# Second expert block: norm, router and expert choice moved into the attention loop; combination of a tile placed ahead of the norm of the tile before it

**Profiler page.** One profiled execution on the slowest core, in us unless ns is written; L12 is line 12 of the kernel. 1 busy time (PEld: TensorE's weight loads), 2 busy tenths in 40 slices (PEclk: granted clock), 3 DMA queues, 4 the chain that ended last, 5 costly groups with the idle time before them and its releaser, 6 DMA issues. The chain is left out here.

```text
span 2573.2 us, 30307 instructions
## 1 busy us (share of the span) xinstructions
PE 2283.8 (89%) x10346; PEld 1692.6 (66%) x10346; DVE 2059.3 (80%) x2555; ACT 1485.7 (58%) x1915; POOL 385.2 (15%) x326
## 2 busy tenths in 40 slices
PE   7999597699999999489999899999759999999990
PEld 3444286588888888365445567777557888888870
DVE  5999854799999998546998689894278999999875
ACT  2454551688888888315323345444217888888862
POOL 0888500100000000200231001000000000000002
PEclk9999798799999999799998889999869999999995
DMA  9200011999999999550002000000079999999975
GB/s 312 83 1 0 11 42 45 369 399 399 400 399 401 400 401 400 196 203 1 1 9 90 17 25 22 21 9 9 28 278 333 399 401 399 401 400 402 400 288 204
DMA packets 230372, 553.07 MB, mean 215 GB/s; under 512 B 15417, under 2 KB 31873, under 8 KB 230048
## 3 DMA queue, kind: packets, MB, share of 16 engines
q1 hardware_dynamic: 211120, 499.61, 51.7%
q0 software_dynamic: 13824, 50.34, 5.2%
q10 hardware_dynamic: 5344, 2.03, 0.3%
HBM read 497.42 MB, written 58.20 MB: 216 GB/s over the span
## 5 line engine op out<-in xcount | busy, mean ns | idle before, releaser
L2574 DVE TENSOR_TENSOR m_ring_low<-ring,m_hw 128x1024 fp32r<-128x1024 f32 x384 | 456.1, 1223 | 39.5 <-ACT m_hw L2241 36.7
L1892 DVE TENSOR_TENSOR m_ring_low<-ring,m_hw 128x1024 fp32r<-128x1024 f32 x384 | 455.6, 1223 | 39.3 <-ACT m_hw L1626 36.9
L1626 ACT ACTIVATE m_hw<-ring 128x1024 fp32r<-128x1024 f32 x384 | 399.1, 1059 | 96.9 <-PE ps L93 75.8
L2241 ACT ACTIVATE m_hw<-ring 128x1024 fp32r<-128x1024 f32 x384 | 399.3, 1059 | 90.7 <-PE ps L93 74.1
L91 PE MATMUL ps<-m_hw,m_xhl 128*128 128x512 f32 x1024 | 411.8, 402 | 8.4 <-DVE m_xhl L2590 4.2
L93 PE MATMUL ps<-m_hw,m_xhl 128*128 128x512 f32 x1024 | 406.2, 397 | 0.0
L92 PE MATMUL ps<-m_ring_low,m_xhl 128*128 128x512 f32 x1024 | 405.3, 396 | 0.0
L463 PE MATMUL ps<-c_hnT,ring 128*128 128x512 f32 x512 | 223.7, 597 | 6.0 <-DMA ring<-in_conv_w_in_dram 4.7
L91 PEld LDWEIGHTS ps<-m_hw,m_xhl 128*128 128x128 f32 x1024 | 193.9, 189 | 52.4 <-DVE m_xhl L2590 4.8
L93 PEld LDWEIGHTS ps<-m_hw,m_xhl 128*128 128x128 f32 x1024 | 193.9, 189 | 45.9
L92 PEld LDWEIGHTS ps<-m_ring_low,m_xhl 128*128 128x128 f32 x1024 | 194.1, 190 | 43.6
(11 more groups left out here) (345 smaller groups left out, 3578.3 us busy)
## 6 DMA issues: line engine op xcount, KB each, us to landing
ring<-in_moe_w_gate_dram SPq DMA_DIRECT2D x64, 2048.0 KB, 16.7
ring<-in_moe_w_up_dram SPq DMA_DIRECT2D x64, 2048.0 KB, 16.9
ring<-in_moe_w_down_dram SPq DMA_DIRECT2D x64, 2048.0 KB, 15.8
y_dram<-m_y SPq DMA_DIRECT2D x32, 512.0 KB, 14.1
y_dram<-m_hr SPq DMA_DIRECT2D x32, 512.0 KB, 14.3
ring<-in_conv_w_in_dram SPq DMA_DIRECT2D x16, 512.0 KB, 7.4
ring<-in_attn_w_in_dram SPq DMA_DIRECT2D x4, 2048.0 KB, 25.8
y_dram<-in_x_dram SPq DMA_DIRECT2D x15, 512.0 KB, 20.2
```

What stands on the lines that cost most here:

```text
L1626: act.activation(hw[:, at % AHEAD, :], src, ACT.Copy).then_inc(high, 1)
L1892: dve.tensor_tensor(lowp(u, q), raw(u, q), hw[:, at % AHEAD, :].bitcast(F32), ALU.subtract).then_inc(low, 1)
L2241: act.activation(hw[:, at % AHEAD, :], src, ACT.Copy).then_inc(high, 1)
L2574: dve.tensor_tensor(lowp(u, q), raw(u, q), hw[:, at % AHEAD, :].bitcast(F32), ALU.subtract).then_inc(low, 1)
```

**Timings so far.**

| what | us |
|---|---|
| median of 3 runs (2573.71 to 2581.74) | 2575.17 |
| the profiled execution's own time | 2575.01 |
| its span | 2573.2 |
| TensorE busy | 2283.8 (89%) |
| VectorE busy | 2059.3 (80%) |
| ScalarE busy | 1485.7 (58%) |
| mean granted TensorE clock | 0.938 of full |
| block 1's front, one tile, eight transposes (L2347 x8) / sixteen router products (L2358 x16) | 0.90 / 1.71 |
| ScalarE's table load ahead of block 1's square root (L2227) | 1.28 |
| block 1's combination and final norm, one tile | 5.64 |

**Computes.**

```python
h = x
for i in range(DEPTH):                       # DEPTH = 2
    hn = rms_norm(h, mix_norm_g[i])
    mix = conformer_conv(hn, ...) if i == 0 else dsa_attention(hn, ...)
    h = h + mix
    h = h + hierarchical_moe(rms_norm(h, ffn_norm_g[i]), ...)
return rms_norm(h, final_norm_g)

def hierarchical_moe(t, ...):                # 4 groups of 8 experts, D_EXPERT = 512
    g_logits = t @ w_group + b_group
    e_logits = t @ w_router + b_router       # of the best group only
    # best group, the two best experts in it, their weights top_w
    # tokens sorted into blocks of 128 rows of one expert each
    # each block: silu(xb @ w_gate[e]) * (xb @ w_up[e]) @ w_down[e]
    # y[token] += weight * row
```

**Modification.** The second expert block calls `moe_block` instead of `moe_old`, which is deleted. The attention loop gets nine more steps. For a finished tile, at fixed steps of the next one, it does mean, root, norm (with a store of the normed rows to DRAM), transposes, a copy of these by ScalarE and eight router products; the expert choice for all tiles comes at the end of the attention stage. The router's weights, biases and gains are loaded by SyncE early in the loop, into space that is free by then. The plan that spreads the search rounds over the steps counts the new work.

```diff
-        SQ_LAG = 5
+        SQ_LAG, MEAN_LAG, ROOT_LAG, NORM_LAG, TURN_LAG, ROUTE_LAG = 5, 6, 7, 8, 10, 12
+        END = NS + ROUTE_LAG + 1
...
-            return 51 * (s // H + 1) + 10 + (1500 if s >= H and s % H == WO_LAG else 0)
+            return 51 * (s // H + 1) + 10 + {WO_LAG: 1500, TURN_LAG: 104, ROUTE_LAG: 187}.get(s % H if s >= H else None, 0)
...
-            return 15 * (s // H + 1) + 20 + (145 if s >= H and s % H == 0 else 0) + (122 if s >= H and s % H == WO_LAG else 0)
+            return 15 * (s // H + 1) + 20 + {0: 145, WO_LAG: 122, MEAN_LAG: 25, NORM_LAG: 150, ROUTE_LAG: 20}.get(s % H if s >= H else None, 0)
...
+            def store(i):
+                sp.wait_ge(f_ready, i + 1)
+                sp.dma_start(g.hr_dram[1][i * P:(i + 1) * P, :], f_hr).then_inc(f_stored, 16)
...
+            pool.wait_ge(qk_used, qk_no[("wo", T - 1)] + 1)
+            front_constants(pool, fr, fr_made)
...
-            for s in range(NS + SQ_LAG + 1):
+            for s in range(END):
...
+                if finished(s, TURN_LAG) is not None:
+                    if finished(s, TURN_LAG) >= 1:
+                        act.wait_ge(qk_done, qk_no[("rt", finished(s, TURN_LAG) - 1)] + 1)
+                    copy_turned(("hn", finished(s, TURN_LAG)), f_hnT)
                 if s + 2 < NS:
                     exps(s + 2)
+                i = finished(s, ROOT_LAG)
+                if i is not None:
+                    act.wait_ge(f_meaned, i + 1)
+                    act.activation(rms[:, i:i + 1], ssum[:, i:i + 1], ACT.Sqrt).then_inc(f_rooted, 1)
...
-                if s >= H and s < NS - H and s % H == SQ_LAG + 2:
+                if s >= H and s < NS - H and s % H == SQ_LAG:
                     q_to_high(s // H + 1)
...
+            def route(i):
+                no = qk_no[("rt", i)]
+                pe.wait_ge(qk_used, no - 1)
+                pe.wait_ge(t_copied, t_no[("hn", i)] + 1)
+                for k in range(KT):
+                    last = pe.matmul(ps[:, 2 * (no % 2), 0:NR], f_hnT[:, k, :], f_wr[:, k, :], start=(k == 0), stop=(k == KT - 1))
+                last.then_inc(qk_done, 1)
...
+                if i is not None:
+                    pe.wait_ge(f_ready, i + 1)
+                    turn(("hn", i), f_hr, KT)
...
+            def norm(i):
+                dve.wait_ge(f_rooted, i + 1)
+                chain(dve.reciprocal(rinv[:, i:i + 1], rms[:, i:i + 1]))
...
+                    dve.wait_ge(f_stored, 16 * i)
+                    dve.wait_ge(p_turned, t_no[("hn", i - 1)] + 1)
+                dve.scalar_tensor_tensor(f_hr, h[:, i, :], rinv[:, i:i + 1], f_gains, ALU.mult, ALU.mult).then_inc(f_ready, 1)
...
+            dve.wait_ge(qk_used, qk_no[("rt", T - 1)] + 1)
+            dve.wait_ge(fr_made, FRONT_CONSTANTS)
+            choose_experts(dve, fr, f_lg, f_rbias, 0, T, chain, chosen)
...
-        moe_old(nc, g, 1, True)
+        moe_block(nc, g, 1, True)
```

More of the change, by code:

```diff
@@ L142, with choose_experts @@
 FRONT_CONSTANTS = 10
-def choose_experts(dve, fr, logits, t0, t1, chain, chosen):
+def choose_experts(dve, fr, logits, bias, t0, t1, chain, chosen):
     n = t1 - t0
@@ L163, in first_best @@
         chain(dve.tensor_reduce(pbest, hit, AX.X, ALU.max))
-    chain(dve.tensor_tensor(lg, logits, fr.rbias.unsqueeze(1).to_broadcast([P, n, NR]), ALU.add))
+    chain(dve.tensor_tensor(lg, logits, bias.unsqueeze(1).to_broadcast([P, n, NR]), ALU.add))
     first_best(gl, gmax, gt, gp, NG)
@@ L646, in choose @@
                 dve.wait_ge(fr_made, FRONT_CONSTANTS)
-                choose_experts(dve, fr, logits[:, t0:t1, :], t0, t1, chain, chosen)
+                choose_experts(dve, fr, logits[:, t0:t1, :], fr.rbias, t0, t1, chain, chosen)
             for i in range(T):
@@ L694, in sem @@
             return g.semaphore(nc, "a_" + name)
-        h, ring, ps, ident, vecs = g.h, g.ring, g.ps, g.ident, g.vecs
+        h, ring, ps, ident, vecs, fr = g.h, g.ring, g.ps, g.ident, g.vecs, g.front
         gcol = vecs[:, V_MIX + KT:V_MIX + 2 * KT]
@@ L737, in attention_block @@
         score = sb("score", [P, offs[T] - offs[2]])
+        f_hr = ring[:, KT * S:KT * S + D]
+        f_hnT = ring[:, KT * S + D:KT * S + 2 * D].rearrange("p (k c) -> p k c", k=KT)
+        f_gains = score[:, 0:D]
+        f_wr = w_ki[:, :, :].rearrange("p k n -> p (k n)")[:, 0:KT * NR].rearrange("p (k n) -> p k n", k=KT)
+        f_rbias = tmp[:, 0, 0:NR]
+        f_lg = kiwi[:, :, :].rearrange("p t n -> p (t n)")[:, 0:T * NR].rearrange("p (t n) -> p t n", t=T)
         tok_hl = nc.alloc_sbuf_tensor_at("a_tok_hl", [P, 2, IH, 2, HD], F32R, offset=nc.sbuf_base - 4 * (offs[T] - offs[2] - 4 * T * HD))
@@ L772, in attention_block @@
         p_turned = sem("p_turned"); t_copied = sem("t_copied"); pv_done = sem("pv_done")
+        route_loaded = sem("route_loaded"); f_meaned = sem("f_meaned"); f_rooted = sem("f_rooted"); f_ready = sem("f_ready"); f_stored = sem("f_stored")
+        fr_made = sem("fr_made"); chosen = sem("chosen")
         o_ready = sem("o_ready"); resid_loaded = [sem(f"resid_loaded{n}") for n in range(2)]
@@ L792, in attention_block, with finished @@
         WO_LAG = 3
-        SQ_LAG = 5
+        SQ_LAG, MEAN_LAG, ROOT_LAG, NORM_LAG, TURN_LAG, ROUTE_LAG = 5, 6, 7, 8, 10, 12
+        END = NS + ROUTE_LAG + 1
+        def finished(s, lag):
+            return s // H - 1 if s >= H and s % H == lag else None
         qk_order, t_order = [("qk", 0), ("qk", 1)], []
-        for s in range(NS + WO_LAG + 1):
+        for s in range(END):
             if s + 2 < NS:
@@ L803, in attention_block @@
                 qk_order.append(("wo", s // H - 1))
+            if finished(s, TURN_LAG) is not None:
+                t_order.append(("hn", finished(s, TURN_LAG)))
+            if finished(s, ROUTE_LAG) is not None:
+                qk_order.append(("rt", finished(s, ROUTE_LAG)))
         qk_no = {u: n for n, u in enumerate(qk_order)}
@@ L875, in _ @@
                 sp.dma_start(resid[i % 2], h_dram[i * P:(i + 1) * P, :]).then_inc(resid_loaded[i % 2], 16)
+                if i == 1:
+                    sp.wait_ge(qk_used, 1)
+                    sp.dma_start(f_wr[:, :, 0:NG], g.dram["moe_w_group"][1].rearrange("(k p) n -> p k n", p=P)).then_inc(route_loaded, 16)
+                    sp.dma_start(f_wr[:, :, NG:NR], g.dram["moe_w_router"][1].rearrange("(k p) n -> p k n", p=P)).then_inc(route_loaded, 16)
+                    sp.dma_start(f_gains, g.dram["ffn_norm_g"][1].partition_broadcast(P)).then_inc(route_loaded, 16)
+                    sp.dma_start(f_rbias[:, 0:NG], g.dram["moe_b_group"][1].partition_broadcast(P)).then_inc(route_loaded, 16)
+                    sp.dma_start(f_rbias[:, NG:NR], g.dram["moe_b_router"][1].partition_broadcast(P)).then_inc(route_loaded, 16)
                 if i >= 2:
                     shift(i)
+                    store(i - 2)
+            store(T - 2)
+            store(T - 1)
+            sp.wait_ge(f_stored, 16 * T)
         @block.gpsimd
@@ L1249, in _ @@
                     output(s // H - 1)
+                i = finished(s, TURN_LAG)
+                if i is not None:
+                    pe.wait_ge(f_ready, i + 1)
+                    turn(("hn", i), f_hr, KT)
+                i = finished(s, ROUTE_LAG)
+                if i is not None:
+                    if i == 0:
+                        pe.wait_ge(route_loaded, 16 * 5)
+                    route(i)
         @block.vector
@@ L1392, in _, with mean, logits @@
             masked(1)
-            for s in range(NS + WO_LAG + 1):
+            def mean(i):
+                dve.wait_ge(squared, i + 1)
+                dve.tensor_scalar(ssum[:, i:i + 1], ssum[:, i:i + 1], 1.0 / D, EPS, ALU.mult, ALU.add).then_inc(f_meaned, 1)
+            def norm(i):
+                dve.wait_ge(f_rooted, i + 1)
+                chain(dve.reciprocal(rinv[:, i:i + 1], rms[:, i:i + 1]))
+                if i == 0:
+                    dve.wait_ge(route_loaded, 16 * 5)
+                else:
+                    dve.wait_ge(f_stored, 16 * i)
+                    dve.wait_ge(p_turned, t_no[("hn", i - 1)] + 1)
+                dve.scalar_tensor_tensor(f_hr, h[:, i, :], rinv[:, i:i + 1], f_gains, ALU.mult, ALU.mult).then_inc(f_ready, 1)
+            def logits(i):
+                no = qk_no[("rt", i)]
+                dve.wait_ge(qk_done, no + 1)
+                dve.tensor_copy(f_lg[:, i, :], ps[:, 2 * (no % 2), 0:NR]).then_inc(qk_used, 1)
+            for s in range(END):
                 if s >= H and s % H == 0:
@@ L1409, in _ @@
                     output(s // H - 1)
+                if finished(s, MEAN_LAG) is not None:
+                    mean(finished(s, MEAN_LAG))
+                if finished(s, NORM_LAG) is not None:
+                    norm(finished(s, NORM_LAG))
+                if finished(s, ROUTE_LAG) is not None:
+                    logits(finished(s, ROUTE_LAG))
+            dve.wait_ge(qk_used, qk_no[("rt", T - 1)] + 1)
```

(2 more changed lines are left out.)

556 lines of the change are left out of this document (removed).

**Effect.** Change in run time: -0.27%.

The changed kernel takes 2570.35 us (median of 20 runs) against 2575.86 for the kernel before (20 runs on the same chip): ratio 0.9973, 95% interval 0.9963 to 0.9984. By the medians that is 5.5 us faster, by the ratio (which is not that of the two medians) about 7, where 20 were forecast, and outside the forecast range of 2543 to 2568. The profiled execution took 2570.48 us, with a span of 2568.7; that of the kernel before took 2575.01, so both are near their medians.

What follows compares the result with a forecast made beforehand. Bound by TensorE and VectorE in the attention loop, a serial chain at the hand-over, and VectorE in the final combination. 2575.2 - 27.5 - 9.5 + 17 = 2555 us, likely between 2543 and 2568.

Steps and rivals of the forecast that it cites:

- The hand-over: From last output landing to block 1's first turned rows: the serial front shrinks, first turn at 1893 us, a gain of 27.5 us.
- the last tile's router products: In the serial front before block 1: the last tile's router products on TensorE take 1.6 us.
- The tail: Final combination: VectorE's wait for the square, 1.22 us in each of eight tiles, is covered by the next combination; 9.5 us gained.
- The expert loop: First to last turn of gathered rows in block 1: it should keep its length, 556.7 us before.
- The loop's 2.4 us a tile: Attention loop: little of the new TensorE, VectorE and ScalarE work is hidden, costing 2.4 us a tile, 17 us in all.
- the router products of a tile: Attention loop: the router products cost TensorE about 0.9 us in each of seven tiles.
- The way to the other side: Attention loop: table loads and in-order waits stall seven tiles by 6 us, 42 in all, giving 2580 us; chance of slower 0.03.

**Why the prediction was right at the hand-over and in the tail, and wrong in the loop.**

The prediction took 27.5 us off at the hand-over to the second expert block and 9.5 off the final combination, put 17 on the attention loop, and came to 2555 us. The kernel took 2570.35, a ratio of 0.9973 to before.

**The hand-over was right.** It was said that norm, router and choice of seven of eight tiles leave the serial stretch. From the last output tile's landing to the first turn of gathered rows, 71.3 us became 44.9: 26.4 us less. One piece was too small: the last tile's router products were put at 1.6 us and took 3.6, with TensorE at the lower clock (0.50) after 5.5 us of waiting.

**The tail was right.** With the next tile's combination in front of a tile's norm, VectorE doesn't wait for ScalarE's square, 1.22 us in each of eight tiles before (9.8 us; the sum had 9.5). From the first combination to the last norm 45.0 us became 34.2. That is 10.8, a little over, since VectorE's wait for the first root fell too, from 1.36 to 0.27 us. Another 2.0 us went between the last expert and the first combination, which no run here took apart.

**The expert loop kept its length,** as said: 556.7 and 556.5 us from first to last turn, though the second expert's weights load later.

**The loop's 2.4 us a tile was the step that failed.** It became 5.1 us a tile, 35.9 in all, against 17. The sum had counted the new instructions and nothing of the granted clock. TensorE's new work came to 17.5 us at full clock, close to the whole term. The other 18.4 us are 4.2 of new idle time and 14.2 of a lower clock. (Within the term, the router products of a tile were taken at 0.9 us, by halving a row of sixteen records; but those sixteen are one tile's eight products, two records each, and occupied TensorE for 1.71 us before and 1.93 in the loop.)

**The main cause of the miss is the lower clock that TensorE got in the loop, 14.2 us, with TensorE's longer waits, 4.2 us of new idle time in all. The sum had no term for either.** About half of that goes back to one moved line, by what it costs in the old kernel. The change also moved the split of the next tile's Q (two copies of 1.05 us by ScalarE) from step 7 of a tile to step 5, right behind the square of 1.04. In the third tile from the loop's first landing, ScalarE was then 3.1 us late with the copy that TensorE waited for, 2.1 of them by the split; TensorE idled 3.67 us, its clock fell from 1.00 to 0.50, and the same four transposes took 1.09 in place of 0.60 us. The prediction gave this line of the diff no term. Moving the split alone to step 5 in the old kernel lengthened the loop by 10.1 us, 9.3 of it clock loss, and the time by 0.22% (interval 0.02 to 0.42), 7.2 us by the medians. That is about half of the 18.9 us by which the loop missed its forecast.

Putting the split at step 3, where ScalarE otherwise waits for TensorE's output product, brought the changed kernel to 2553.36 us (ratio 0.9894, interval 0.9851 to 0.9936), 17 us off. That this is close to what the forecast had missed by (15.4) is in the main a coincidence: the same edit took the old kernel from 2576.74 to 2563.13 (0.9937, 0.9912 to 0.9963), so most of the gain was there to be had before the change. With the split at step 3 in both kernels the change is worth 10 to 11 us, still well short of 20.

It is not enough to take the split away from the square. At step 9, between the new square root and the new copy of the normed tile, it left the loop at 446.1 us and the time at 2569.55: there TensorE idles 1.87 us behind the split. Nor is it the table loads alone: without the square root, and with it without fourteen loads of 1.28 us, the loop lost 3.1 us, all in its first two tiles. Nor TensorE's work alone: with 10.2 us of the router's work left out the loop lost 2.6. The rest came back as idle time and clock loss, in part because TensorE then waited for VectorE, 1.91 us in place of 0.35 at one such place.

**The way to the other side** that was named had stalls of 6 us in each of seven tiles, 42 in all, from table loads and in-order waits. Its size is near the 35.9 us measured, its mechanism is not what came: TensorE's idle time grew by 4.2 us over all seven tiles, and the table loads were worth 3.1 us with the split at step 5.

The page "TensorE: Matmul & The Clock Gate" of the Trainium skill (section "HAM oscillation — how this bites in real kernels") tells of a kernel in which each short burst of matmuls is followed by a wait for a transfer, and the clock falls to half rate again behind each. The traces here show the fall from 1.00 to 0.50 behind waits too, here behind waits for ScalarE's copies, and not behind every such wait. The page "ScalarE: Activation LUTs" of the Trainium skill (section "What ACT_TABLE_LOAD costs") puts a switch of function set at about 2.66 us, a load of 1283 ns and a drain. The trace has the 1283 ns but no drain beside it: from the end of the accumulator read at 1554.73 us to the start of the root at 1556.05 it is 1.3 us, and the measurement decides.

**What stays open.** About half of the loop's miss is not taken apart. Of the 14.2 us of clock loss, 6.4 came in the first tile of the loop, and there the changed kernel loses 6.8 to 10.2 us wherever the split stands, the old one at most 2.5. With the split at step 3, two table loads stand ahead of TensorE's waits in that tile (1.18 and 1.09 us); whether they make its 10.2 us was not tried with the split out of the way, and with the split at step 5 and no loads the tile still lost 7.3. The changed kernel with the split left at step 7, which would price the moved line in its own surroundings, was not run either. The divisions into idle time, clock loss and work come from one execution of each kernel, and with the split at step 3 the four runs of the changed kernel spread from 2546 to 2563, the profiled one being the slowest.

**What to carry to other kernels.**

Work that is folded into a pipelined loop costs its instructions plus the idle gaps that it opens, and on TensorE a gap can be paid again in clock: here 4.2 us of additional idle time came with 14.2 us of clock loss. Place side work of a helper engine in the steps where it already waits for long (here some 15 us for the output product), not next to other side work, and check each moved line of a diff for this, small ones too. When a part is taken out and the time doesn't follow, ask which wait is left or has grown before concluding that the part was free. And when an edit repairs the changed kernel, try it on the old one too: here most of the repair was a gain that the old kernel could have had.

**What the hardware showed that was not expected.**

- In the changed kernel, waits of TensorE of 2.5 to 3.7 us in the loop were each followed by a stretch at the lower clock (0.50), but not by one of fixed length: about 7 us behind the wait of 3.67, about 20 behind one of 2.85. Shorter waits met it too: in the changed kernel's profiled execution with the split at step 3, two waits of 1.18 and 1.09 us in short steps came just ahead of a fall to 0.50 at about 1453 us.
- The kernel before, with nothing changed but the step at which two copies of 1.05 us are issued, moves by 20 us: 2563.13 with step 3, 2583.34 with step 5 (beside 2576.74 and 2576.14 with step 7).
- Sixteen records of a 128x36 float32 product are eight products; they took 1.93 us in the loop at full clock and 3.60 at the lower.
